# Turning the decayed keys and the forward outputs of a gated linear attention layer by transposing transfers

### What is the reference?

```python
def gla_chunked(q, k, v, log_a, s0):
    ...
    cum = jnp.cumsum(log_a, axis=3)
    last = cum[:, :, :, -1:, :]
    q_e = q * jnp.exp(cum)
    k_e = k * jnp.exp(-cum)
    scores = jnp.where(tri, jnp.einsum('bhnid,bhnjd->bhnij', q_e, k_e), 0.0)
    o_intra = jnp.einsum('bhnij,bhnjv->bhniv', scores, v)
    ds = jnp.einsum('bhnjd,bhnjv->bhndv', k * jnp.exp(last - cum), v)
    decay = jnp.exp(last[:, :, :, 0, :])
    ...

def mix_output(o_gla, g, cb, cc, cx, conv_fn, conv_w, gla_g, w_out):
    b_, n = g.shape[:2]
    o32 = o_gla * lax.rsqrt(jnp.mean(o_gla * o_gla, axis=-1, keepdims=True) + EPS)
    o = (o32.astype(g.dtype) * gla_g).reshape(b_, n, GLA_VW) * jax.nn.silu(g)
    y_conv = cb * conv_fn(cc * cx, conv_w)
    return jnp.concatenate([o, y_conv], axis=-1) @ w_out
```

### What does the change do?

kf is turned by a transposing transfer from SBUF to SBUF on the SP queue, straight into kdec, and og by another, straight into mixgla. The TensorE transposes, their PSUM banks and the copies are gone; the kf of the first tile's backward unit, which nobody reads turned, is not turned at all. Waits on TensorE and ScalarE become waits on the transfers' semaphores. Each transfer of og also waits until the state matmuls have read the v tile that it overwrites. The second norm's tiles are turned by TensorE as before.

```diff
--- before.py
+++ after.py
@@ -177,8 +177,6 @@
         for j in range(6):
             i = n * 6 + j
             steps.append(("group", j))
-            if i >= 4 and i % 4 == 0 and i // 4 <= NT:
-                steps.append(("out", i // 4 - 1))
             if i >= 1 and i % 4 == 1 and i // 4 < NT:
                 steps.append(("forward", i // 4))
     return steps
@@ -344,6 +342,11 @@
         j = i - (160 - 4 * NT)
         return etmp[j % 6] if j >= 0 else etmp[i % 2]
 
+    def kdec_turn(i):
+
+        t, d = UNITS[i]
+        return 16 * t if d == "b" else 16 * (t + 1)
+
     def halo_sp(u):
 
         return nearer["fb"[u]] if u < 2 else sp_h[u % 2]
@@ -390,6 +393,8 @@
         slab_in = [stack.enter_context(nc.semaphore(f"slab_in{i}")) for i in range(NSLAB + 1)]
         wga_in = {d: stack.enter_context(nc.semaphore(f"wga_in_{d}")) for d in "fb"}
         xt_in = [stack.enter_context(nc.semaphore(f"xt_in{i}")) for i in range(4)]
+        kdec_in = [stack.enter_context(nc.semaphore(f"kdec_in{i}")) for i in range(2)]
+        og_in = stack.enter_context(nc.semaphore("og_in"))
         out_done = stack.enter_context(nc.semaphore("out_done"))
         block = stack.enter_context(nc.Block())
 
@@ -505,21 +510,16 @@
                     for h in range(4):
                         ins = pe.matmul(ps[:, h * 128:(h + 1) * 128], lhsT=ke[i % 2][:, h, :], rhs=tile_of(qe, t)[:, h, :], start=True, stop=True)
                     ins.then_inc(P.sem, P.tick(*key, "sc"))
-                    pt = bank(*key, "kt")[:].bitcast(BF16)
-                    pe.wait_ge(V.sem, V.at(*key, "kf"))
-                    for h in range(4):
-                        ins = pe.transpose(out=pt[:, h * 128:(h + 1) * 128], in_=kf[i % 2][:, h, :], identity=identb[:])
-                    ins.then_inc(P.sem, P.tick(*key, "kt"))
 
             def chain(t):
-                pe.wait_ge(A.sem, A.at("u", t, "b", "kdec"))
+                pe.wait_ge(kdec_in[0], 16 * t)
                 if t == NT - 1:
                     pe.wait_ge(A.sem, A.at("v", 1, NT - 2))
                     pe.wait_ge(V.sem, V.at("v", 1, NT - 1))
                 own_state(("chain", t), kdec_of(t, "b"), v_sb[:, t, :])
 
             def forward(t):
-                pe.wait_ge(A.sem, A.at("u", NT - 1, "f", "kdec"))
+                pe.wait_ge(kdec_in[1], 16 * NT)
                 pe.wait_ge(V.sem, V.at("u", NT - 1, "f", "sT"))
                 if t == 0:
                     pe.wait_ge(A.sem, A.at("chain", 1, "Sp"))
@@ -544,13 +544,6 @@
                         ins = pe.matmul(ps[:, hh * 256:(hh + 1) * 256], lhsT=kdec[:, h * 128:(h + 1) * 128],
                                         rhs=v[:, h * 256:(h + 1) * 256], start=True, stop=True)
                     ins.then_inc(P.sem, P.tick(*key, "S", half))
-
-            def out(t):
-                pt = bank("f", t, "og")[:].bitcast(BF16)
-                pe.wait_ge(V.sem, V.at("f", t, "og"))
-                for j in range(8):
-                    ins = pe.transpose(out=pt[:, j * 128:(j + 1) * 128], in_=og[:, j * 128:(j + 1) * 128], identity=identb[:])
-                ins.then_inc(P.sem, P.tick("f", t, "og"))
 
             pe.wait_ge(pack_in, 16)
             ps = bank("rows")
@@ -640,12 +633,9 @@
                                 late(i)
                         elif what == "forward":
                             forward(at)
-                        elif what == "out":
-                            out(at)
                 elif kind == "outproj":
                     if n == 0:
-                        pe.wait_ge(A.sem, A.at("mixgla"))
-                        pe.wait_ge(V.sem, V.at("mixgla"))
+                        pe.wait_ge(og_in, 16 * NT)
                         pe.wait_ge(V.sem, V.at("conv", 7, 1))
                     for t in range(NT):
                         ps = bank(kind, n, t)
@@ -807,10 +797,6 @@
                         act.wait_ge(V.sem, V.at("u", *UNITS[i - 2], "kf"))
                     act.activation(out=E1[i % 2][:], in_=cum[:], func=AF.Exp, scale=-1.0 / 16).then_inc(A.sem, A.tick(*key, "E1"))
                     act.activation(out=E2[i % 2][:], in_=cum[:], func=AF.Exp, scale=1.0 / 16).then_inc(A.sem, A.tick(*key, "E2"))
-                if part == "scores" and (d == "f" or t > 0):
-                    act.wait_ge(P.sem, P.at(*key, "kt"))
-                    act.activation(out=kdec_of(t, d), in_=B.of(*key, "kt")[:].bitcast(BF16)[:, 0:512], func=AF.Copy).then_inc(A.sem, A.tick(*key, "kdec"))
-                    B.give(A, *key, "kt")
 
             def chain(t):
                 if t == NT - 1:
@@ -826,7 +812,7 @@
 
             def forward(t):
                 if t > 0:
-                    act.wait_ge(P.sem, P.at("f", t - 1, "og"))
+                    act.wait_ge(og_in, 16 * t)
                 for h in range(4):
                     act.wait_ge(P.sem, P.at("f", t, "o", h // 2))
                     ps = B.of("f", t, "o", h // 2)
@@ -838,12 +824,6 @@
                 act.activation(out=stat[:, 20:24], in_=stat[:, 20:24], func=AF.Exp, scale=-0.5).then_inc(A.sem, A.tick("f", t, "rs"))
                 if t < NT - 1:
                     forward_state(t + 1)
-
-            def out(t):
-                if t % 2 == 0:
-                    act.wait_ge(P.sem, P.at("f", t, "og"))
-                    act.activation(out=v_sb[:, t, :], in_=B.of("f", t, "og")[:].bitcast(BF16), func=AF.Copy).then_inc(A.sem, A.tick("mixgla"))
-                    B.give(A, "f", t, "og")
 
             act.wait_ge(P.sem, P.at("rows"))
             act.activation(out=cT[:], in_=B.of("rows")[:, 0:32], func=AF.Silu).then_inc(A.sem, A.tick("cT"))
@@ -898,6 +878,8 @@
                             unit(what, *at)
                 elif kind == "conv":
                     if n == 0:
+                        act.wait_ge(kdec_in[0], 16 * (NT - 1))
+                        act.wait_ge(kdec_in[1], 16 * NT)
                         forward_state(0)
                     for what, at in walk(kind, n):
                         i2 = (2 * n + at // 3) % 2
@@ -1093,7 +1073,8 @@
                     dve.tensor_tensor(out=tile_of(q_sb if d == "f" else qeb, t), in0=tile_of(q_sb, t), in1=heads(E1[i % 2][:]), op=ALU.mult).then_inc(V.sem, V.tick())
                     dve.wait_ge(A.sem, A.at(*key, "E2"))
                     if i >= 2:
-                        dve.wait_ge(P.sem, P.at("u", *UNITS[i - 2], "kt"))
+                        if kdec_turn(i - 2):
+                            dve.wait_ge(kdec_in[i % 2], kdec_turn(i - 2))
                     dve.tensor_tensor(out=ke[i % 2][:], in0=tile_of(k_sb, t), in1=heads(E2[i % 2][:]), op=ALU.mult).then_inc(V.sem, V.tick(*key, "ke"))
                     dve.wait_ge(V.sem, V.n)
                     for h in range(4):
@@ -1104,9 +1085,6 @@
                     dve.tensor_tensor(out=half_sT[d][:], in0=heads(B.of(*key, "sc")[:]), in1=TRI[d].unsqueeze(1).to_broadcast([128, 4, 128]),
                                       op=ALU.mult).then_inc(V.sem, V.tick())
                     B.give(V, *key, "sc")
-                    if t == 0 and d == "b":
-                        dve.wait_ge(P.sem, P.at(*key, "kt"))
-                        B.give(V, *key, "kt")
                     if d == "f":
                         dve.wait_ge(V.sem, V.n)
                         dve.tensor_tensor(out=tile_of(k_sb, t), in0=half_sT["b"][:], in1=half_sT["f"][:], op=ALU.add).then_inc(V.sem, V.tick(*key, "sT"))
@@ -1133,12 +1111,6 @@
                     dve.wait_ge(V.sem, V.n)
                     dve.tensor_tensor(out=og[:, h * 256:(h + 1) * 256], in0=o_n[h % 2][:], in1=sg_sb[:, t, h * 256:(h + 1) * 256],
                                       op=ALU.mult).then_inc(V.sem, V.tick("f", t, "og"))
-
-            def out(t):
-                if t % 2 == 1:
-                    dve.wait_ge(P.sem, P.at("f", t, "og"))
-                    dve.tensor_copy(out=v_sb[:, t, :], in_=B.of("f", t, "og")[:].bitcast(BF16)).then_inc(V.sem, V.tick("mixgla"))
-                    B.give(V, "f", t, "og")
 
             def conv_group(ch, at):
                 i, half, c = 2 * ch + at // 3, at // 3, at % 3
@@ -1414,14 +1384,23 @@
                 if kind == "q":
                     sp.wait_ge(P.sem, P.at("l", 0, 1, "b"))
                     sp.dma_start(out=glagb[:], in_=glag_d.partition_broadcast(128)).then_inc(glag_in, 16)
+                if kind == "v" and n == 0:
+                    for u, (t, d) in enumerate(UNITS):
+                        if kdec_turn(u):
+                            sp.wait_ge(V.sem, V.at("u", t, d, "kf"))
+                            sp.dma_start(out=kdec_of(t, d).rearrange("p (h i) -> p h i", h=4), in_=kf[u % 2][:].rearrange("p h i -> p (h i)"), transpose=True).then_inc(kdec_in[u % 2], 16)
                 if kind == "g" and n == 0:
                     sp.wait_ge(V.sem, V.at("u", *UNITS[-1], "kf"))
                     load_gate_bias(2)
                 if kind == "mod" and n == 20:
```

(6 more changed lines are left out.)

### What does the profiler show before the change?

The page is one execution under the profiler, slowest core; times in us unless marked ns, Lnnn a source line. Parts: engine busy times, 40 slices in busy tenths (PEclk is TensorE's granted clock), DMA queues, the critical chain, the costliest instruction groups (busy, mean ns, idle before and its releaser), DMA issues.

```text
span 1708.4 us, 21683 instructions; the slowest of 8 cores (1701.2 to 1708.4 us)
## 1 busy us (share of the span) xinstructions
PE 1584.6 (93%) x8013; PEld 749.1 (44%) x8142; DVE 548.6 (32%) x942; ACT 347.1 (20%) x687; POOL 285.6 (17%) x257
## 2 busy tenths in 40 slices
PE   2588889889999999999999999999999999999997
PEld 2233444444444444444444444444444444444443
DVE  2356741793355522243110220110220011220047
ACT  3410760564323211132001001000001100000124
POOL 2000000000000003331000351000450000540048
PEclk9999889999999999999999999999999999999998
DMA  9999596767889795944987354442455342455434
GB/s 232 188 168 169 180 170 102 114 100 130 125 136 149 127 231 114 145 87 86 145 139 124 60 88 86 88 72 52 74 99 95 54 87 38 73 103 94 71 90 161
DMA packets 50343, 198.54 MB, mean 116 GB/s; under 512 B 2240, under 2 KB 2496, under 8 KB 46784
## 3 DMA queue, kind: packets, MB, share of 16 engines
q0 software_dynamic: 43760, 159.78, 56.1%
q1 hardware_dynamic: 6480, 37.35, 6.4%
HBM read 348.52 MB, written 8.39 MB: 209 GB/s over the span
## 4 chain that ended last, share of the span: by engine, by line
PE 79%; DMA 10%; DVE 4%; issue 3%; POOL 2%; ACT 1%; POOLq 0%; DVEq 0%; ACTq 0%; SPq 0%
PE psf L418 55%; PE psf L694 14%; DMA slab<-w_kv 5%; PE psf L575 2%; POOL xres L1371 2%; DMA slab<-w_mod 2%; DMA xt<-xs 2%; DMA slab<-w_out 2%; PE psf L664 1%; PE psf L427 1%; DVE kf L1100 1%; PE psf L684 1%; PE psf L412 1%; DVE sp_u L1085 0%; DVE h2T L1186 0%
## 5 line engine op out<-in xcount | busy, mean ns | idle before, releaser
L418 PE MATMUL psf<-h2T,slab 128*128 128x512 bf16 x2634 | 579.0, 379 | 2.8
L418 PEld LDWEIGHTS psf<-h2T,slab 128*128 128x128 bf16 x2688 | 262.7, 98 | 319.3 <-issue 4.0
L1371 POOL TENSOR_TENSOR xres<-xres,etmp 128x512 f32<-128x512 f32 x160 | 218.3, 1369 | 236.3 <-DVE etmp L1208 226.3
L694 PE MATMUL psf<-slab,hT 128*128 128x512 bf16 x1128 | 247.9, 379 | 1.3
L418 PE MATMUL psf<-hxT,slab 128*128 128x512 bf16 x1024 | 225.3, 379 | 0.0
L1340 DVE TENSOR_TENSOR hT<-psf,sgate 128x512 bf16<-128x512 f32 x88 | 60.8, 691 | 481.6 <-PE psf L418 481.6
L938 ACT ACTIVATE sgate<-psf 128x512 bf16<-128x512 f32 x88 | 52.5, 597 | 779.9 <-PE psf L418 761.2
L1208 DVE TENSOR_TENSOR etmp<-psf,bc 128x512 f32<-128x512 f32 x160 | 110.6, 691 | 278.6 <-PE psf L694 175.9
L694 PEld LDWEIGHTS psf<-slab,hT 128*128 128x128 bf16 x1152 | 112.7, 98 | 135.9
L418 PEld LDWEIGHTS psf<-hxT,slab 128*128 128x128 bf16 x1024 | 99.3, 98 | 119.0 <-issue 4.1
L418 PE MATMUL psf<-slab,hxT 128*128 128x512 bf16 x496 | 116.3, 387 | 1.1 <-issue 0.3
(11 more groups left out here) (195 smaller groups left out, 1046.7 us busy)
## 6 DMA issues: line engine op xcount, KB each, us to landing
slab<-w_mod POOLq DMA_DIRECT2D x24, 2048.0 KB, 18.0
slab<-w_ffn_gate POOLq DMA_DIRECT2D x11, 2048.0 KB, 15.7
slab<-w_ffn_up POOLq DMA_DIRECT2D x11, 2048.0 KB, 15.2
slab<-w_ffn_down POOLq DMA_DIRECT2D x12, 1536.0 KB, 12.1
xt<-xs SPq DMA_DIRECT2D x16, 1024.0 KB, 11.1
slab<-w_in POOLq DMA_DIRECT2D x6, 2048.0 KB, 28.6
slab<-w_conv POOLq DMA_DIRECT2D x8, 1536.0 KB, 23.4
xres<-xs SPq DMA_DIRECT2D x8, 1024.0 KB, 12.7
```

What stands on the lines that cost most here:

```text
L418: ins = pe.matmul(ps, lhsT=lhs(k), rhs=rhs(k), start=(k == 0), stop=(k == KC - 1))
L694: ins = pe.matmul(ps[:], lhsT=hT[:, c, t * 128:(t + 1) * 128], rhs=slab[:, c, :], start=(c == 0), stop=(c == nk - 1))
L1371: pool.tensor_tensor(out=x, in0=x, in1=added_in(added[0])[:], op=ALU.add).then_inc(G.sem, G.tick("res", added[0]))
```

### How fast was the old version?

| | before |
|---|---|
| time, three runs | 1708.65, 1896.05 and 1955.59 us |
| profiled execution, its time | 1709.92 us |
| its span on the slowest core (of 1701.2 to 1708.4) | 1708.4 us |
| TensorE busy | 1584.6 us, 93% |
| VectorE busy | 548.6 us, 32% |
| ScalarE busy | 347.1 us, 20% |
| GpSimd busy | 285.6 us, 17% |
| DMA queue of GpSimd (weights) | 159.78 MB, 56.1% of 16 engines' span |
| DMA queue of SP | 37.35 MB, 6.4% |
| mean granted clock of TensorE | 0.976 to 0.985 |

### What did the forecast say?

VectorE was taken to set the pace in the recurrence units and TensorE in the convolution. Savings of 1 to 2 and some 4 us, summed as 5 to 6 us, took 1708.65 to 1703 us, range 1695 to 1740.

### What happened to the run time?

New time over old: 1.0268, so slower.

The kernel with the change takes 1756.78 us (median of four runs, 1754.98 to 1760.15). Against the kernel before (1707.45 and 1708.65 us) the ratio is 1.0268, with a 95% interval of 1.0213 to 1.0323: it is slower by 2.7%. Times and ratios here come from runs in which neither die showed a lower granted clock, except that the medians of the experiments are over all runs of a kernel, which moves them by less than 1 us.

A forecast was written before the change was run, and what follows sets the result against it.

The forecast's parts named there:

- The landing time: Recurrence units: a 128 KB transposing transfer of kf lands in 3 to 6 us, inside a window of 7.9 us.
- The share of busy DMA engines: Both stretches, recurrence and convolution: DMA engines are busy 0.75 of the time, so weights should not be held up much.
- The window of the outputs: Convolution: transposed outputs have the whole time between two forward steps, the last wanted only after the convolution; no cost added.
- The slower case: Recurrence: transfers of 13 us or more stall VectorE before ke, units 4.9 to 7.5 us, about 1745 us; over 2% slower 0.18.
- The gain: TensorE transposes removed: 1 to 2 us of at most 6.1 in recurrence units, some 4 of at most 4.9 in convolution.

### Why was the prediction wrong?

The prediction was 1703 us in a range of 1695 to 1740; the time was 1756.78 us. The main cause: each key tile (kf) and output tile (og) crosses the DMA engines in pieces of 256 bytes, and such a transfer, when it was issued early in a pair of weight loads, took some 16 to 25 us to land, instead of 2.5 to 3 with none in flight. There are only two buffers for kf and one for og, so VectorE and ScalarE stand until the landing, and through them TensorE. With plain copies of whole rows in the same places the kernel took 0.9999 times the time before; with plain copies cut into 256-byte pieces it took 1757.28 us, as long as the change; with the weight loads cut to a quarter and the transposing transfers kept, 1700.15 us; with a buffer for every transposing transfer and full weight loads, 1716.00 us.

- **The landing time, the step that failed.** The prediction put a 128 KB transposing transfer at 3 to 6 us, because a plain one of 1024 KB landed in 11.1 us, and so inside the 7.9 us that a kf has before VectorE needs its buffer. It scaled by bytes. Measured are 2.5 us with no load in flight and, over the eight cores, 16.7 to 23.9 us for the two late keys at each pair of weight loads. The size of the pieces makes the difference, as plain copies in 256-byte pieces took nearly as long, 19.3 and 22.9 us against 20.5 and 23.3. With it grows the number of packets: a whole-row copy of a kf was 144, 9 per DMA engine (432 for three), the transposing one 544, 34 per engine (8,160 for 15). The 25 more, at the 0.40 us of an engine that a weight packet takes, make an estimate of 10 us. On one core two keys issued 1.6 and 6.4 us after a pair of loads began took 20.5 and 23.3 us transposing and 11.1 and 10.5 us as whole-row copies, which is 9.4 and 12.8 us more. That the engines take one packet of each queue in turn fits this difference, and also that in the 22 us from 386 us the queue of the keys moved 669 packets and that of the weights 828; the turns themselves are not recorded. They do not give the whole landing: the same estimate from the landing without a load is 2.5 + 34 x 0.40 = 16 us against 20.5, and 2.0 + 9 x 0.40 = 5.6 us against 11.1, so some 4 to 6 us of either kind stay unexplained. The Trainium skill's page "DMA: Bandwidth & Descriptors", section "Queues, rings and completion order", says that each engine goes round its queues packet by packet. The trace agrees as far as those counts, 669 and 828, go; that the packets which the profile counts are the same unit is not shown.
- **The share of busy DMA engines.** The prediction read that the DMA engines are busy 0.75 of the time and took from it that the weights would hardly be held up. That was true of the weights, TensorE waited for none of them in the two stretches, but it was the wrong side of the question. The 0.75 averaged bursts away: in the kernel before the profile has the DMA engines at 1.02 from 340 to 362 us, with a pair of weight loads in flight, and at 0.01 from 366 to 376. The Trainium skill's page "Advanced Engine Details and Errata", section "X-Bar Transpose (TRN2)", has transposing transfers as fast as regular ones. By themselves they nearly are, 2.5 us against 2.0 for a kf; beside a weight load they are not, up to 23.9 against 11.1 us, and there the measurement decides.
- **The window of the outputs.** The prediction gave the transfer of an og the whole time between two forward steps and added nothing for it. In the kernel before the first og was finished at 467.7 us and ScalarE wrote into the same buffer again at 475.1, 7.4 us later. Its landings ran up to 24.8 us on the slowest core. ScalarE stood for them, VectorE behind ScalarE, and TensorE waited 20.93 us for a copy that VectorE had next in its list. With only the outputs turned by transfers the kernel took 1743.12 us, with only the keys 1729.63 us.
- **The slower case.** The prediction priced a slower outcome at 1745 us. That this is near the result is luck: it came from a loss of 2.6 us in every one of 16 units and nothing for the outputs. In fact only five of 15 keys landed after a wait of VectorE had begun, 23.2 us together on core 6, and the outputs' stretch lost more than the keys' (32.5 and 22.6 us). Its chance of 0.18 was too low, since the landing was priced from transfers of another stretch and with larger pieces. It also counted 16 transfers of keys where the change has 15, which alters nothing here.
- **The gain.** The prediction took 1 to 2 us off in the units and some 4 in the convolution for the TensorE work that falls away. With the weight loads cut to a quarter, where the transfers land in time, the stretch of kf is 0.6 us shorter than before (82.0 against 82.6) and that of og 3.2 us (120.8 against 124.0), so both terms are near and a little high. As forecast, the first one turned into other waits: TensorE waited 9.5 us for ke there, and 9.6 us for kf and ke in the kernel before. That kernel is 9.8 us faster than the one before in all; the other 6 us lie outside the two stretches, and part may come from the lighter loads themselves.
- **What a stall costs beyond itself.** No step of the prediction had the clock. TensorE's granted clock was 0.68 in the 26 us around the second pair of late keys, and a group of 16 matmuls took 5.08 us behind a wait of 7.41 us instead of 3.62.

### What carries over to other kernels?

Price a new transfer by its number of packets and by what is in flight when it is issued, not by its bytes and by a mean load: look for bursts in the profile's DMA row and read the landing time inside a burst. A rearranging or transposing transfer that takes work off TensorE needs as many buffers as its worst landing covers, and a consumer that isn't next in line; with a buffer for each, this change cost 0.4% instead of 2.7%, and still gained nothing. Where an in-order engine stands at a wait for a transfer, read what else is queued behind it, since here the dearest wait was that of TensorE for an unrelated copy (20.93 us).

### What did the runs show of the hardware that was not expected?

- A queue that moves 0.16 MB in small packets gets nearly as many packets through as one that moves 3.33 MB in large ones (669 and 828 in 22 us), and still its transfers take 20.5 and 23.9 us.
- Small packets bring the delay without any transposing: plain copies in 256-byte pieces landed nearly as late (19.3 and 22.9 us) as transposing transfers (20.5 and 23.3 us).
- Issuing a transposing transfer of a kf occupied the SP queue for 1.17 us at the least, a plain one of the same tile for 0.46 us.
- Cores of one execution differ by how a late landing meets their work: spans of 1728.1 and 1756.4 us for the same program. TensorE's longest stall in the outputs' stretch was 4.8 us on the first and 20.93 us on the second; the remaining 12 us of the difference are not traced one by one.
